# Hybrid layer with 32 experts: seven expert slots, packed weights and one transfer per expert

**Trace summary.** How to read it: one execution, slowest core, us unless ns; L and a number is a source line. 1 busy time by engine, 2 the same in 40 slices (tenths; PEclk the granted TensorE clock), 3 DMA queues, 4 the chain that set the end, 5 groups by cost and what they waited for, 6 DMA issues and landing times.

```text
span 716.5 us, 8408 instructions
## 1 busy us (share of the span) xinstructions
PE 631.0 (88%) x3525; PEld 425.6 (59%) x3525; DVE 230.3 (32%) x515; ACT 144.2 (20%) x358; POOL 13.1 (2%) x18
## 2 busy tenths in 40 slices
PE   4899999999999999999999999949667585779996
PEld 2488868855787788988888745524132341324344
DVE  2004536444396561663411114601020120211133
ACT  3004213222331205111200012110010110102134
POOL 1000000000101100100000000000000000000000
PEclk9999999999999999999999999989998897989998
DMA  8973344343520309216139697299999999999901
GB/s 266 332 185 118 119 169 185 118 178 118 117 101 18 118 0 276 78 27 261 65 124 336 256 370 292 120 393 420 422 419 422 422 421 421 422 421 420 379 3 59
DMA packets 63183, 168.23 MB, mean 235 GB/s; under 512 B 22350, under 2 KB 27944, under 8 KB 50728
## 3 DMA queue, kind: packets, MB, share of 16 engines
q1 hardware_dynamic: 63144, 167.68, 62.7%
HBM read 166.62 MB, written 1.05 MB: 234 GB/s over the span
## 4 chain that ended last, share of the span: by engine, by line
PE 72%; DMA 18%; SPq 5%; DVE 2%; ACT 1%; issue 1%; ACTq 0%
PE ps L597 70%; DMA s_wslot<-w_exp_up 10%; DMA s_work<-w_exp_up 3%; DMA s_segments<-w_exp_up 3%; DMA s_wslot<-w_exp_down 2%; SPq L481 2%; PE ps L682 1%; DMA s_cst<-cst 1%; SPq L533 1%; SPq L534 1%; SPq L492 0%; SPq L508 0%; DVE s_xn L1527 0%; ACT s_work L1264 0%; PE ps L618 0%
## 5 line engine op out<-in xcount | busy, mean ns | idle before, releaser
L597 PE MATMUL ps<-s_hT,s_wslot 128*128 128x256 f32 (+1 forms) x976 | 212.4, 382 | 2.2 <-DMA s_wslot<-w_in 1.6
L597 PEld LDWEIGHTS ps<-s_hT,s_wslot 128*128 128x128 f32 (+1 forms) x976 | 179.8, 189 | 28.7 <-issue 2.6
L597 PE MATMUL ps<-s_wslot,s_work 128*32 128x512 f32 (+1 forms) x368 | 71.2, 637 | 22.7 <-DMA s_work<-w_exp_up 8.1
L597 PE MATMUL ps<-s_work 128*32 128x512 f32 (+9 forms) x296 | 83.4, 463 | 8.6 <-DMA s_wslot<-w_exp_up 7.2
L597 PE MATMUL ps<-s_segments,s_work 128*32 128x512 f32 (+2 forms) x144 | 58.0, 554 | 16.0 <-DMA s_wslot<-w_exp_up 16.0
L597 PE MATMUL ps<-s_wslot,s_hT 128*128 128x512 f32 (+1 forms) x224 | 67.4, 457 | 0.0
L597 PEld LDWEIGHTS ps<-s_wslot,s_hT 128*128 128x128 f32 x224 | 35.1, 191 | 28.8 <-issue 28.6
L597 PEld LDWEIGHTS ps<-s_wslot,s_work 128*32 128x32 f32 x368 | 18.4, 123 | 48.4 <-issue 21.5
L1992 DVE TENSOR_TENSOR s_kv_swa<-s_kv_swa,ps 128x256 f32<-128x256 f32 x8 | 3.4, 422 | 130.9 <-ACT s_kv_swa L1445 130.9
L597 PEld LDWEIGHTS ps<-s_work 128*32 128x32 f32 (+2 forms) x296 | 25.9, 135 | 28.7 <-issue 18.2
L597 PEld LDWEIGHTS ps<-s_segments,s_work 128*32 128x32 f32 (+1 forms) x144 | 18.1, 148 | 30.2 <-DMA s_wslot<-w_exp_up 17.8
(11 more groups left out here) (332 smaller groups left out, 705.1 us busy)
## 6 DMA issues: line engine op xcount, KB each, us to landing
s_wslot<-w_in SPq DMA_DIRECT2D x12, 2048.0 KB, 7.9
s_wslot<-w_exp_gate SPq DMA_DIRECT2D x19, 1024.0 KB, 12.6
s_wslot<-w_exp_up SPq DMA_DIRECT2D x19, 1024.0 KB, 14.6
s_wslot<-w_exp_down SPq DMA_DIRECT2D x19, 1024.0 KB, 15.2
s_work<-w_exp_gate SPq DMA_DIRECT2D x7, 1024.0 KB, 12.5
s_work<-w_exp_up SPq DMA_DIRECT2D x7, 1024.0 KB, 13.7
s_work<-w_exp_down SPq DMA_DIRECT2D x7, 1024.0 KB, 15.0
s_segments<-w_exp_gate SPq DMA_DIRECT2D x6, 1024.0 KB, 11.0
```

The source lines that it names most:

```text
L597: return pe.matmul(out, lhsT, rhs, start=start, stop=stop, skip_group_check=True)
```

**Starting point.**

- time, median of 3 (lowest to highest): 719.68 us (717.67 to 723.22)
- the profiled execution: its own time, span: 718.27 us, 716.5 us
- TensorE busy: 631.0 us (88%)
- VectorE, ScalarE busy: 230.3, 144.2 us
- moved by the DMA queues: 168.23 MB, mean 235 GB/s
- mean granted TensorE clock: 0.964

**Reference program.**

```python
h = rmsnorm(x, g_mix);  seg = split_proj(h @ w_in)
ys = stack([swa_mixer(..), hgrn2_mixer(..), nsa_mixer(..), mamba2_mixer(..)])
yp = einsum('nblc,nce->nble', ys, w_branch)
x = x + einsum('blne,nble->ble', sigmoid(seg['merge_gate']), yp) @ w_out
x = x + hier_moe(rmsnorm(x, g_ffn), ...)     # 32 experts, top-1 group, top-2 experts in it
x = x + (p @ w_ple_proj) * sigmoid(rmsnorm(x, g_ple) @ w_ple_gate)
return rmsnorm(x, g_final)

def hier_moe(h, w_grp, w_exp, w_gate, w_up, w_down):
    ...
    a = einsum('td,edf->tef', ht, w_gate); u = einsum('td,edf->tef', ht, w_up)
    out = out + einsum('tef,efd,te->td', silu(a) * u, w_down, comb)
```

**Patch.**

- The host packs the weights: each ring item is one array in the layout of its slot, loaded by one transfer (before, `swa` took 17 and `nq` 16); the vectors come inside `cst`, transposed already; `p` comes transposed, together with `w_ple_proj`.
- Gate, up and down of an expert lie side by side in `w_expert`; experts 0 to 27 come in one 3 MB transfer each, which waits for `down_done` of the expert seven before. Experts 28 to 31 still come as gate and up first, then down.
- Seven slots: `mid` and `aux` are new, made of the space of many small buffers, which move into them. `w_ple_proj` loads after expert 30's gate and up.
- At the start the loads are reordered, and the first projection is split so that it begins with the first 128 tokens.

```diff
-        e_slot = [work, first_free[0], first_free[1], first_free[2], arena]
+        e_slot = [work, first_free[1], first_free[0], first_free[2], arena, mid, aux]
...
-            def load_gate_up(e):
-                slot, quad = e_slot[e % NSLOT], e // 4
-                if e >= NSLOT:
-                    sp.wait_ge(gu_done, (e - NSLOT) // 4 + 1)
-                sp.dma_start(slot[:, 0:2048], w_gate[e]).then_inc(ld_gu[quad % 2], 16)
-                sp.dma_start(slot[:, 2048:4096], w_up[e]).then_inc(ld_gu[quad % 2], 16)
-            def load_down(e):
+            def load_expert(e):
                 slot, quad = e_slot[e % NSLOT], e // 4
                 if e >= NSLOT:
                     sp.wait_ge(down_done, (e - NSLOT) // 4 + 1)
-                sp.dma_start(slot[:, 4096:6144], w_down[e]).then_inc(ld_dn[quad % 2], 16)
+                sp.dma_start(slot[:, 0:SLOT_E], w_exp[e, :, :]).then_inc(ld_gu[quad % 2], 16)
+            def load_gate_up(e):
+                slot, quad = e_slot[e % NSLOT], e // 4
+                sp.wait_ge(gu_done, (e - NSLOT) // 4 + 1)
+                sp.dma_start(slot[:, 0:4096], w_exp[e, :, 0:4096]).then_inc(ld_gu[quad % 2], 16)
+            def load_down(e):
+                slot = e_slot[e % NSLOT]
+                sp.wait_ge(down_done, (e - NSLOT) // 4 + 1)
+                sp.dma_start(slot[:, 4096:6144], w_exp[e, :, 4096:6144]).then_inc(ld_dn, 16)
...
             sp.wait_ge(wo_done, 3)
-            load_gate_up(3)
-            load_down(3)
+            load_expert(3)
             sp.wait_ge(wo_done, 4)
-            load_gate_up(4)
-            load_down(4)
-            sp.dma_start(w_ple, a["w_ple_proj"][0].rearrange("(c p) n -> p c n", p=P)).then_inc(ld_ple, 16)
-            for e in range(5, 8):
+            load_expert(4)
+            load_expert(5)
+            sp.wait_ge(rt_done, 1)
+            for e in range(6, 28):
+                load_expert(e)
+            for e in (28, 29, 30):
                 load_gate_up(e)
-            for e in range(5, 8):
+            sp.wait_ge(gu_done, QUADS - 1)
+            sp.dma_start(aux[:, 0:2560], a["w_ple_proj"]).then_inc(ld_ple, 16)
+            load_gate_up(31)
+            for e in (28, 29, 30, 31):
                 load_down(e)
-            for quad in range(2, QUADS):
-                for e in range(4 * quad, 4 * quad + 4):
-                    load_gate_up(e)
-                for e in range(4 * quad, 4 * quad + 4):
-                    load_down(e)
...
-                pe.wait_ge(ld_gu[k % 2], 128 * (k // 2 + 1))
+                pe.wait_ge(ld_gu[k % 2], 64 * (k // 2 + 1))
...
-                        pe.wait_ge(ld_p, 16)
-                        for k in range(2):
-                            for r in range(QT):
-                                last = pe.transpose(ps[:, 2, ...], p_tok[:, ...], ident)
-                        last.then_inc(ple_T, 1)
                         norm_T(1, 0)
```

The loads at the start:

```diff
-            for q in range(QT):
-                sp.dma_start(xv[:, q, :], x_dram[:, q, :]).then_inc(ld_x[q], 16)
-            sp.dma_start(cst[:, 0:C_BIAS], a["cst"][:, 0:C_BIAS]).then_inc(ld_cst, 16)
-            rows(V_GMIX, a["g_mix"][0].rearrange("(c p) -> c p", p=P), 8)
...
+            sp.dma_start(xv[:, 0, :], x_dram[:, 0, :]).then_inc(ld_x[0], 16)
+            sp.dma_start(cst[:, 0:C_FIRST], a["cst"][:, 0:C_FIRST]).then_inc(ld_first, 16)
+            sp.dma_start(xv[:, 1, :], x_dram[:, 1, :]).then_inc(ld_x[1], 16)
             load(0)
-            for dst, src in ((sinks, "attn_sinks"), (alog, "ssm_A_log"), (dtb, "ssm_dt_bias"), (dskip, "ssm_D")):
-                sp.dma_start(dst, a[src][0].partition_broadcast(P)).then_inc(ld_small, 16)
             load(1)
-            sp.dma_start(cst[:, C_BIAS:C_LOAD], a["cst"][:, C_BIAS:C_LOAD]).then_inc(ld_bias, 16)
+            sp.dma_start(cst[:, C_FIRST:C_LOAD], a["cst"][:, C_FIRST:C_LOAD]).then_inc(ld_cst, 16)
+            sp.dma_start(mid[:, 0:HEADS * 3 * P], a["cst"][:, C_BIAS:C_ONES]).then_inc(ld_bias, 16)
```

More of the change, by code:

```diff
@@ L44 @@
 NSA_KV, NSA_GATE, SSM_Z, SSM_X, SSM_DT, MERGE = 3328, 4096, 4120, 4632, 5400, 5408
+ORDER = (0, 2, 1, 3)
 SLOTS = 3
@@ L48 @@
 SLOT = KD * 776
-C_ID, C_TRI64, C_BLK64, C_TRI32 = 0, 128, 256, 384
-C_CM32, C_CM64, C_SCAN, C_CBIAS = 512, 516, 518, 774
+C_ID, C_VEC, C_SMALL = 0, 128, 218
+C_FIRST = 250
+C_TRI64, C_BLK64, C_TRI32 = 250, 378, 506
+C_CM32, C_CM64, C_SCAN, C_CBIAS = 634, 638, 640, 896
 C_CVALID = C_CBIAS + HEADS * QT * N_CMP
 C_IOTA = C_CVALID + QT * N_CMP
-C_BIAS = C_IOTA + EXPERTS
-C_MOE = C_BIAS + HEADS * 3 * P
-C_SEL4 = C_MOE
+C_SEL4 = C_IOTA + EXPERTS
 C_SEL2 = C_SEL4 + 32
 C_LOAD = C_SEL2 + 64
-C_ONES = C_LOAD
+C_BIAS = C_LOAD
+C_ONES = C_BIAS + HEADS * 3 * P
 C_ALL = C_ONES + 2 * P
@@ L132, in hybrid_layer @@
         xn = sb("xn", QT * D)
-        hT = sb("hT", KD * T)
+        mid, aux = sb("mid", SLOT_E), sb("aux", SLOT_E)
+        hT = aux[:, 0:KD * T]
         cst = sb("cst", C_LOAD)
[L135 to L139, removed]
+        junk = sb("junk", P)
+        kv_swa, kv_slc, kv_win = aux[:, 4096:4864], aux[:, 4864:5632], sb("kv_win", 768)
+        q_swa, q_nsa = mid[:, 3072:4096], mid[:, 4096:5120]
+        kvc_raw = aux[:, 3072:4096]
         kc_raw, vc_raw = kvc_raw[:, 0:512], kvc_raw[:, 512:1024]
@@ L170, in hybrid_layer @@
         ident = cst[:, C_ID:C_ID + P]
+        vec = cst[:, C_VEC:C_VEC + V_ALL]
+        sinks, alog, dtb, dskip = (cst[:, C_SMALL + 8 * k:C_SMALL + 8 * (k + 1)] for k in range(4))
         tri64, blk64 = cst[:, C_TRI64:C_TRI64 + P], cst[:, C_BLK64:C_BLK64 + P]
@@ L176, in hybrid_layer @@
         cvalid = cst[:, C_CVALID:C_IOTA].rearrange("p (q c) -> p q c", q=QT)
-        iota = cst[:, C_IOTA:C_BIAS]
+        iota = cst[:, C_IOTA:C_SEL4]
         sum4, sum2 = cst[:, C_SEL4:C_SEL2], cst[:, C_SEL2:C_LOAD]
-        bias = cst[:, C_BIAS:C_BIAS + HEADS * 3 * P].rearrange("p (g j b k) -> p g j b k", g=2, j=4, b=3)
+        bias = mid[:, 0:HEADS * 3 * P].rearrange("p (g j b k) -> p g j b k", g=2, j=4, b=3)
         xv = x[:, :].rearrange("p (q d) -> p q d", q=QT)
@@ L184, in hybrid_layer @@
         yT_b, yT_d = q_swa, q_nsa
-        uT = cst[:, C_BIAS:C_BIAS + KD * T]
-        spare = cst[:, C_BIAS + KD * T:C_BIAS + HEADS * 3 * P]
+        uT = mid[:, 0:KD * T]
+        spare = mid[:, KD * T:HEADS * 3 * P]
         sc = wk(768, 0).rearrange("p (u k) -> p u k", u=2)
@@ L200, in hybrid_layer @@
         csT = wk(512).rearrange("p (g t) -> p g t", g=2)
-        w2k, w2v = wk(128).rearrange("p (c d) -> p c d", c=2), wk(128).rearrange("p (c d) -> p c d", c=2)
+        w2kv = wk(256)
+        w2k, w2v = (w2kv[:, 128 * k:128 * (k + 1)].rearrange("p (c d) -> p c d", c=2) for k in range(2))
         h_k, h_b = xn[:, 0:1024], xn[:, 1024:2048]
@@ L260, in hybrid_layer @@
         assert so[0] <= 512, so[0]
-        comb = kv_win[:, 0:QT * EXPERTS]
-        wr = kv_win[:, 64:64 + KD * 36]
+        rt = cst[:, C_FIRST:C_FIRST + 792]
+        comb = cst[:, C_FIRST + 792:C_FIRST + 856]
+        one32 = cst[:, C_FIRST + 856:C_FIRST + 888]
+        assert C_FIRST + 888 <= C_IOTA
         gffn = yT_a[:, :]
[L266 to L269, removed]
+        ys = [arena[:, SLOT_E:SLOT_E + 512], gth[1][:, :]]
+        sil, act_tok, actT = kv_win[:, 0:256], kv_win[:, 256:512], kv_win[:, 512:768]
+        wr = work[:, SLOT_E:SLOT_E + KD * 36]
+        strict, ones = (work[:, SLOT_E + 288 + k * P:SLOT_E + 288 + (k + 1) * P] for k in range(2))
         gath = work[:, SLOT_E:SLOT_E + 1024].rearrange("p (c s) -> p c s", c=KD)
@@ L276, in hybrid_layer @@
         ys_last = work[:, SLOT_E:SLOT_E + 1024]
[L277 to L284, removed]
+        pT_ple, w_ple = aux[:, 0:512], aux[:, 512:2560].rearrange("p (c n) -> p c n", c=2)
+        sq_junk, f_sil, f_act = aux[:, 0:1024], aux[:, 1024:1536], aux[:, 1536:2048]
+        gf = aux[:, 2560:3584]
+        x3T = aux[:, 4096:6144].rearrange("p (c t) -> p c t", c=KD)
+        plev = mid[:, 4096:6144].rearrange("p (q d) -> p q d", q=QT)
+        tail_gth = [arena[:, 4096:4608], arena[:, 4608:5120]]
+        ld_cmp, ld_first, ld_cst, ld_bias = sem("ld_cmp"), sem("ld_first"), sem("ld_cst"), sem("ld_bias")
         ld_x = [sem("ld_x0"), sem("ld_x1")]
-        ld_moe, ld_p = sem("ld_moe"), sem("ld_p")
+        ld_moe, ld_gf = sem("ld_moe"), sem("ld_gf")
         ld_w = [sem(f"ld_w{i}") for i in range(SLOTS)]
@@ L345, in pair_cols @@
-        def pair_cols(c0):
-            return [(g * HD, w_in[:, :, c0 + g * 256:c0 + (g + 1) * 256]) for g in range(2)]
         items = []
[L351 to L364, removed]
@@ L375, in hybrid_layer, with item @@
-        item("wo0", [(0, 4096, w_out[:, :, 0:512])], wo_done, 3)
+        def item(name, freed_by, count):
+            items.append((name, freed_by, count))
+        item("gz", proj_done, 3)
+        item("swa", proj_done, 6)
+        item("nkv", proj_done, 10)
+        item("nq", proj_done, 12)
+        item("w1k", cmp_hid, 1)
+        item("w1v", cmp_hid, 1)
```

(172 more changed lines are left out.)

112 lines of the change are left out of this document (39 added, 73 removed).

**Outcome.** The kernel now needs 1.7% more time.

| | before | after |
|---|---|---|
| time, median | 719.04 us (4 runs) | 731.24 us (730.92 to 733.28, 4 runs) |
| ratio after to before | | 1.0172, 95% interval 1.0135 to 1.0209: slower by 12.2 us |
| span of the profiled execution | 716.5 us | 729.0 us |
| TensorE busy | 631.0 us | 634.1 us |
| packets, MB moved | 63183, 168.23 | 11126, 168.22 |

The account below looks back on a forecast made before the run. The prediction took the expert stage as the bound, with weights at full transfer rate and TensorE waiting for them. It summed 719.7 + 20 (ring) - 9 (start 8, transposes 1) to about 731, stated as 730 us, range 714 to 739.

Parts of the forecast that it names:

- The queue runs dry in each quad, and a ring of landing plus own work closes: Expert stage: 22.4 us of queued transfers don't outlast 22.9 us until slots come free; cycle 33.3 us, 3.5 more than before.
- The ring costs 20 us: Expert stage: six landings of 10.4 us and five spans of 22.9 put quad 6 at 650.8 against 630.80, 20 us later.
- The start and the removed transposes of p, the input of the per-layer embedding, give back 9 us: Start: bias near 21 instead of 31.5 us and earlier first products, taken as 8 us; removed transposes of p, 1 us.
- The removed transposes of p give 1 us: Transposes of p, no longer done in the kernel: claimed to give 1 us.
- Keeping the last four experts apart shortens nothing: End of the expert stage: loading the last four experts apart gains nothing; w_ple_proj moves behind them, hidden.
- 731 us: Whole kernel: the forecast sum, 719.7 + 20 - 9, about 731; stated as 730. Slower was given 0.63.
- The way to the other side, a time near 715 us: Whole kernel: 3 MB landing in some 8.5 us, start giving 10, ring costing 8; faster by over 1% given 0.12.

**Why the prediction was right, and which of its terms were off.**

**The main cause of the slowdown is that in the expert stage each quad now waits for a transfer which is issued only when the quad before it has finished, and this was forecast.** A quad of four experts needs 12 MB. Before, gate and up of the next experts were reloaded as soon as the gate and up products had read them, so the queue was never empty and a cycle was as long as its bytes, 29.8 us. After, all three matrices of an expert come in one transfer, issued only when the down products of the slot's last quad are done. With seven slots the next quad has three of its experts and lacks the fourth, so each cycle is a closed ring: issue and landing of that one 3 MB transfer (9.9 us), then the quad's work up to its last down product (22.0 to 23.2 us), 32.4 us on average. From the end of quad 0's down products to quad 6's first product this made 171.9 us where there were 156.9: 15.0 us lost, of a span that is 12.5 us longer.

Three measurements carry this. With the other three experts of each cycle cut to a third of their bytes, the rate in the stage fell from 382 to 192 GB/s and the time stayed, 731.5 against 731.2 us: the total of the bytes no longer bound it. With gate and up in a transfer ahead of the down matrix, the release unchanged, the landing that the ring holds fell to 7.4 to 8.7 us and the time to 718.6 us. With gate and up also released by their own products again, and seven slots kept, the time was 706.7 us. Undone in this order, the merging cost 12.6 us and the late release another 11.9, while the rest of the change (two slots more, packing, the new start, the order at the end) brings 12.5 us against the kernel before.

Point by point:

- *The queue runs dry in each quad, and a ring of landing plus own work closes:* right. The transfers' share in the stage fell from 1.01 to 0.91.
- *The ring costs 20 us:* right in kind, too large by 5 us. I took 10.4 us for the landing, it was 9.9, and 22.9 us for the quad's own work, it was 22.5; over six landings and five spans that is 3 and 2 us. I had worked out the landing from 7.9 us for 2 MB, the median of twelve transfers before the expert stage; where 2 MB stood in the ring in place of 3, they landed in 7.4 to 8.7 us.
- *The start and the removed transposes of p, the input of the per-layer embedding, give back 9 us:* this is the step that failed; they gave 2.45 us up to the end of the first quad's down products. The wait for the bias (2.3 us) went, the half clock that followed it (32.9 to 36.3 us) went, and the first products began 1.3 us earlier. I took 8 us from how much earlier the bias would land (10 us), but the wait that ended with that landing was only 2.3 us; beyond it there was only the cost of the half clock behind it to be had there. Then 2.1 us were lost again, since the first products now began at half clock: the clock was full from 17.2 us on, in place of 12.4 before the change. With six useless matmuls put around the first transposes, so that TensorE worked from 4.5 us on, the first 16 products took 7.13 us in place of 9.20 and the kernel 727.5 us. By the merge the gain was 3.3 us.
- *The removed transposes of p give 1 us:* they gave nothing. From the last stretch of the merge, the stage before the experts, to the first gather of tokens the kernel took 0.8 us more, with TensorE's clock at half for 3.4 us at the router, where it had been full before. The missing transposes alone don't decide it: with the useless matmuls at the start these transposes were missing too, and the clock stayed full there. What they add wasn't tried.
- *Keeping the last four experts apart shortens nothing:* wrong, though the sum didn't use it. With them loaded like the others the kernel took 736.7 us, 5.4 us more, since `w_ple_proj`, the weights of the per-layer embedding, then waits behind 3 MB of down matrices.
- *731 us:* measured 731.24. The nearness is luck in part: the loss was 5 us smaller than forecast and the gain 6.5 us smaller, and the two cancel.
- *The way to the other side, a time near 715 us:* with its own terms (8 us lost in the ring, 10 gained at the start, 1 by the transposes) the sum is 717, not 715. It needed a 3 MB landing of 8.5 us, and the six landings took 9.8 to 10.0.

The Trainium skill has a price for the landing: "DMA: Bandwidth & Descriptors", section "Anatomy of one DMA — SWDGE (gpsimd) path", fits 2.0 us plus bytes over 436 GB/s for transfers issued from GpSimd, an estimate of 9.2 us for 3 MB. The trace has 9.8 to 10.0 us for transfers issued from SyncE, a little above it, and the measured number decides.

**What to carry to other kernels.**

In a stage that is bound by transfers, ask of every slot what releases it and what is queued in the meantime: the queue stays full only while the bytes already issued take longer than the time to the next release. In this kernel the three transfers behind the awaited one were done 1 to 2.5 us before the next issue. Merging transfers makes each one wait for the latest release of its parts and makes its reader wait for the last of them; here the kernel with seven slots took 706.7 us with the old, finer release and 731.2 us with the merged one, where the kernel before, with five slots and the finer release, took 719.0. An earlier arrival is worth only the wait that it ended, so take the gain from the row of the wait, not from the difference of two landings.

**What the runs showed of the hardware.**

- TensorE began at half clock (1.2 of 2.4 GHz), and how long that lasted hung on how busy it was: in the changed kernel, with an idle gap of 1.6 us among the first transposes and one of 0.7 us behind them, the clock was full from 17.2 us on; with useless matmuls put there, from 4.5 us on, it was full from 9.9 us on. These times are those of the first clock event in each trace. The rows of the profile give the granted clock as 1.00 in these first microseconds; the half speed is seen in the matmuls themselves, 1.10 us each at 128x512 against 0.59. In the Trainium skill, "TensorE: Matmul & The Clock Gate", section "What's actually happening", the throttled state is the default and activity releases it; the trace agrees, with these two times.
- Longer rows moved hardly faster: with seven slots and the finer release, the full queue moved 425 to 428 GB/s with an expert in rows of 16 KB and 8 KB per partition, against 420 to 422 before the change with three rows of 8 KB. That is about 1%.
- The clock is part of the ring's length. While TensorE waits for the awaited expert the granted clock falls to half, and the products then begin at half. The windows of the changed kernel around quad 1's first product at 481.27 us show it (length, busy us of PE, PEld, DVE, ACT and POOL, granted clock, DMA share, GB/s):

```profile
475.00:480.00 5.00, 0.00 (x0) 0.00 (x0) 0.00 (x0) 0.00 (x0) 0.00 (x0) 0.50 1.08 467
480.00:485.00 5.00, 3.73 (x20) 0.97 (x24) 0.00 (x0) 0.00 (x0) 0.00 (x0) 0.52 0.93 398
485.00:490.00 5.00, 5.00 (x48) 1.20 (x40) 0.00 (x0) 0.00 (x0) 0.00 (x0) 1.00 1.08 460
```

In the five whole cycles the products ran at half clock for 3.5, 5.4, 3.1, 5.3 and 3.1 us, and the quads' own work took 22.2, 23.2, 22.0, 23.1 and 22.0 us. Before the change TensorE also began at half clock there (granted 0.52 from 541 to 545 us and 0.50 from 571 to 575), but the queue stayed full at 419 to 422 GB/s, so the transfers hid it.
